# HGRN attention levels: two chunks in one matmul, the two triangles of one tile

## What was changed

The queries of a level are no longer written next to their own chunk's keys but into the row of the neighbouring chunk: chunk 2p of hZ holds the keys of chunk 2p and the queries of chunk 2p+1, and chunk 2p+1 the keys of 2p+1 and the queries of 2p. One matmul of the two gives the entries of chunk 2p on one side of the diagonal and those of chunk 2p+1, turned, on the other. A mask for both triangles gathers them into `hpair` (two tiles of 128 columns). At the end of the head the upper triangles go to the even chunks of `hattn`; TensorE turns the two tiles, and the upper triangles of the turned ones go to the odd chunks.

```diff
@@ constants
             m = (r[:, None] // (2 * h) == r[None, :] // (2 * h)) & (r[:, None] % (2 * h) < h) & (r[None, :] % (2 * h) >= h)
+            m = m | m.T
@@ TensorE, level
                     a, b = hkk[:, t * S:(t + 1) * S], hqq[:, t * S:(t + 1) * S]
+                    for c in range(TT):
+                        last = mm(w[:, c * P:(c + 1) * P], a[:, c * P:(c + 1) * P], b[:, c * P:(c + 1) * P],
+                                  start=True, stop=True)
                 else:
                     pe.wait_ge(sem("h_z"), 7 * t + l)
-                    a = b = hZ[:, l % 2, :]
-                for c in range(TT):
-                    last = mm(w[:, c * P:(c + 1) * P], a[:, c * P:(c + 1) * P], b[:, c * P:(c + 1) * P],
-                              start=True, stop=True)
+                    z = blocks(hZ[:, l % 2, :])
+                    for p in range(2):
+                        last = mm(w[:, p * P:(p + 1) * P], z[:, 2 * p, :], z[:, 2 * p + 1, :], start=True, stop=True)
                 last.then_inc(wk_done[2 + l % 2], 1)
+
+            def pair_turn(t):
+
+                pe.wait_ge(sem("h_pair"), t + 1)
+                turn_tile(("pt", t), 2, hpair, 2)
@@ TensorE, step 9 of a head
                     elif s == 9:
+                        pair_turn(t)
                         head_states(t)
@@ VectorE, gather
-                    free(nc.vector.copy_predicated(blocks(hattn), mask.bitcast(I32), blocks(ps[:, :])),
-                         ("level", t, l))
-                dve.drain()
+                    free(nc.vector.copy_predicated(blocks(hpair), mask.broadcast_to([P, 2, P]).bitcast(I32),
+                                                   blocks(ps[:, 0:2 * P])), ("level", t, l))
+                dve.drain()
+
+            def above_diagonal(t, odd, src):
+
+                into = hattn.rearrange("p (a o b) -> p a o b", a=2, o=2)[:, :, odd, :]
+                mask = C("neg").rearrange("p (a b) -> p a b", a=1).broadcast_to([P, 2, P])
+                return nc.vector.copy_predicated(into, mask.bitcast(I32), blocks(src))
@@ VectorE, nearest
+                def later(a, odd):
+                    return a.rearrange("p (a o n c) -> p a o n c", a=2, o=2, c=2 * half)[:, :, odd, :, half:]
...
                 TTop(halves(z, 0), halves(tile(hkk, t), 0), halves(e, 0), ALU.mult)
-                TTop(halves(z, 1), halves(tile(hqq, t), 1), halves(e, 1), ALU.mult)
+                for odd in range(2):
+                    TTop(later(z, 1 - odd), later(tile(hqq, t), odd), later(e, odd), ALU.mult)
                 dve.drain().then_inc(sem("h_z"), 1)
@@ VectorE, projections before the levels
+                if n == 0:
+                    nc.vector.memset(hpair, 0.0)
@@ VectorE, end of a head
                 gather(t, LEVELS - 1)
+                dve.drain().then_inc(sem("h_pair"), 1)
 
                 dve.wait_ge(sem("h_eb"), 2 * t + 2)
                 TTop(hZ[:, 2, :], tile(hqq, t), hE[:, 1, :], ALU.mult)
                 copy(s_eb, hE[:, 1, P - 1::P])
+                above_diagonal(t, 0, hpair)
                 dve.drain()
...
+                ps = wait_full(dve, ("pt", t))
+                free(above_diagonal(t, 1, ps[:, 0:2 * P]), ("pt", t))
                 ps = wait_full(dve, ("hs", t))
```

More of the change, by code:

```diff
@@ L272, in block_kernel @@
         hkt, hS = carve(early, at, 3, P), carve(early, at, 3, P)
+        hpair = carve(early, at, 2 * P)
         at = [r1]
@@ L1656, in gather @@
                 ps = wait_full(dve, ("level", t, l))
-                mask = C("lev", l).rearrange("p (a b) -> p a b", a=1).broadcast_to([P, TT, P])
+                mask = C("lev", l).rearrange("p (a b) -> p a b", a=1)
                 if l == 0:
@@ L1660, in gather @@
                         dve.wait_ge(wk_done[2], uses[("ho", t - 1)][1] + 1)
-                    free(TTop(blocks(hattn), blocks(ps[:, :]), mask, ALU.mult), ("level", t, l))
+                    free(TTop(blocks(hattn), blocks(ps[:, :]), mask.broadcast_to([P, TT, P]), ALU.mult), ("level", t, l))
                 else:
-                    free(nc.vector.copy_predicated(blocks(hattn), mask.bitcast(I32), blocks(ps[:, :])),
-                         ("level", t, l))
+                    free(nc.vector.copy_predicated(blocks(hpair), mask.broadcast_to([P, 2, P]).bitcast(I32),
+                                                   blocks(ps[:, 0:2 * P])), ("level", t, l))
                 dve.drain()
+            def above_diagonal(t, odd, src):
+                into = hattn.rearrange("p (a o b) -> p a o b", a=2, o=2)[:, :, odd, :]
+                mask = C("neg").rearrange("p (a b) -> p a b", a=1).broadcast_to([P, 2, P])
+                return nc.vector.copy_predicated(into, mask.bitcast(I32), blocks(src))
             def one_plus(rows, e, one_e, exp_done, one):
```

## The computation

```python
def step(state, inp):
    qc, kc, ic, gc = inp
    bcum = jnp.cumsum(gc, axis=2)
    diff = bcum[:, :, :, None, :] - bcum[:, :, None, :, :]
    decay = jnp.exp(jnp.where(causal[:, :, None], diff, -jnp.inf))
    attn = jnp.einsum('bhtd,bhsd,bhtsd->bhts', qc, kc, decay)
    intra = jnp.einsum('bhts,bhsv->bhtv', attn, ic)
    inter = jnp.einsum('bhtd,bhdv->bhtv', qc * jnp.exp(bcum), state)
    ...
```

## Where the time went without the edit

| what | value |
|---|---|
| time, median of 3 runs | 1946.58 us (1944.97 to 1946.78) |
| profiled execution: its time, its span | 1946.08 us, 1944.3 us |
| TensorE matmul busy | 1898.3 us, 98% of the span |
| TensorE weight load busy | 1561.9 us, 80% |
| VectorE busy | 1014.5 us, 52% |
| ScalarE busy | 1084.4 us, 56% |
| stretch 85 to 130 us: TensorE, VectorE, ScalarE busy | 44.88, 28.93, 21.31 of 45 us |
| stretch 130 to 175 us | 44.18, 29.50, 25.45 of 45 us |
| stretch 175 to 215 us | 39.75, 24.45, 22.94 of 40 us |
| stretch 215 to 255 us | 37.98, 29.59, 24.55 of 40 us |
| stretch 255 to 300 us | 41.52, 29.42, 27.59 of 45 us |
| stretch 400 to 800 us | 399.63, 146.55, 154.93 of 400 us |

### Its profile

The page is one execution under the profiler, slowest core; times in us unless marked ns, Lnnn a source line. Parts: engine busy times, 40 slices in busy tenths (PEclk is TensorE's granted clock), DMA queues, the critical chain, the costliest instruction groups (busy, mean ns, idle before and its releaser), DMA issues.

```text
span 1944.3 us, 26271 instructions
## 1 busy us (share of the span) xinstructions
PE 1898.3 (98%) x9382; PEld 1561.9 (80%) x9382; DVE 1014.5 (52%) x1637; ACT 1084.4 (56%) x1512; POOL 255.4 (13%) x299
## 2 busy tenths in 40 slices
PE   7999989999999999999989999999999989999998
PEld 6877778877888888878878888888788878888886
DVE  5466664435513232458888877688632273133134
ACT  7555566534433333454578997688574554344343
POOL 0100001110111111111111111111111101111110
PEclk9999999999999999999999999999999989999999
DMA  7854458853888889869877768877979839998884
GB/s 226 191 120 111 129 143 204 184 119 91 201 192 195 192 194 193 193 134 211 178 170 185 175 161 212 199 180 169 221 171 197 188 88 215 194 191 194 193 180 112
DMA packets 94346, 339.99 MB, mean 175 GB/s; under 512 B 10488, under 2 KB 10488, under 8 KB 93984
## 3 DMA queue, kind: packets, MB, share of 16 engines
q0 software_dynamic: 42480, 153.64, 43.7%
q1 hardware_dynamic: 47232, 169.14, 30.3%
q10 hardware_dynamic: 4528, 15.81, 2.3%
HBM read 334.27 MB, written 4.28 MB: 174 GB/s over the span
## 4 chain that ended last, share of the span: by engine, by line
PE 81%; DVE 10%; ACT 2%; DMA 2%; DVEq 2%; issue 2%; ACTq 1%; SPq 0%
PE bank L384 21%; PE bank L386 20%; PE bank L385 20%; DVE ssum L2042 5%; PE bank L495 2%; PE bank L497 2%; PE bank L496 2%; DMA wl<-in_weights 1%; PE work L512 1%; PE work L464 1%; PE bank L399 1%; PE bank L401 1%; PE bank L400 1%; DVE xt L2076 1%; PE work L762 1%
## 5 line engine op out<-in xcount | busy, mean ns | idle before, releaser
L958 ACT ACTIVATE wh<-raw 128x1024 fp32r<-128x1024 f32 x295 | 312.2, 1058 | 600.7 <-PE bank L386 535.0
L384 PE MATMUL bank<-XAh,wh 128*128 128x512 f32 x1392 | 549.2, 395 | 11.8 <-DVE XAl L1571 9.2
L386 PE MATMUL bank<-XAh,wl 128*128 128x512 f32 x1392 | 543.1, 390 | 0.0
L385 PE MATMUL bank<-XAl,wh 128*128 128x512 f32 x1392 | 542.7, 390 | 0.0
L938 POOL DMA_DIRECT2D wl<-in_weights x295 | 255.2, 865 | 1659.0 <-ACT wl L959 1622.6
L384 PEld LDWEIGHTS bank<-XAh,wh 128*128 128x128 f32 x1392 | 262.0, 188 | 69.7 <-issue 13.2
L959 ACT ACTIVATE wl<-raw 128x1024 fp32r<-128x1024 f32 x295 | 307.7, 1043 | 0.0
L386 PEld LDWEIGHTS bank<-XAh,wl 128*128 128x128 f32 x1392 | 261.9, 188 | 55.4
L385 PEld LDWEIGHTS bank<-XAl,wh 128*128 128x128 f32 x1392 | 262.1, 188 | 53.8 <-issue 0.7
L384 PE MATMUL bank<-XBh,wh 128*128 128x512 f32 x720 | 282.2, 392 | 0.4 <-DVE wl L1518 0.4
L385 PE MATMUL bank<-XBl,wh 128*128 128x512 f32 x720 | 280.6, 390 | 0.0
(11 more groups left out here) (354 smaller groups left out, 2130.4 us busy)
## 6 DMA issues: line engine op xcount, KB each, us to landing
raw<-in_weights SPq DMA_DIRECT2D x294, 512.0 KB, 6.4
wl<-in_weights POOLq DMA_DIRECT2D x287, 512.0 KB, 7.9
arena<-scratch ACTq DMA_DIRECT2D x20, 512.0 KB, 5.3
wraw<-in_weights SPq DMA_DIRECT2D x12, 512.0 KB, 7.3
raw<-in_weights SPq DMA_DIRECT2D x8, 384.0 KB, 3.6
wl<-in_weights POOLq DMA_DIRECT2D x8, 384.0 KB, 6.1
h<-in_xT SPq DMA_DIRECT2D x4, 512.0 KB, 7.4
spill<-cst ACTq DMA_DIRECT2D x8, 256.0 KB, 5.6
```

The costliest lines, as they stand in the source:

```text
L384: mm(bank[s][:, 0:w], hi, tile(X[0], k, w), start=(n == 0), stop=False)
L385: mm(bank[s][:, 0:w], hi, tile(X[1], k, w), start=False, stop=False)
L386: last = mm(bank[s][:, 0:w], lo, tile(X[0], k, w), start=False, stop=(n == len(kts) - 1))
L958: act_(wh[j % 4][:, :], raw[a % 2][:, :], ACT.Copy)
```

## Timing with the edit

The edit hardly moved the run time (-0.4%).

The changed kernel takes 1938.38 us (median of 6 runs, 1936.62 to 1940.11) against 1946.68 us for the kernel before in the same session; the ratio of the two is 0.996, 95% interval 0.995 to 0.9971. That is 8.3 us less. The profiled execution after took 1938.12 us, with a span of 1936.3 us.

The account below looks back on a forecast made before the run. The prediction took TensorE to set the pace in the HGRN stretch. Halved matmuls save 12.2 us, turns cost 1.2 and waits for VectorE 3.5, leaving 7.5 us: 1939 us, between 1935 and 1944.5 us.

Parts of the forecast that it names:

- a level saves 0.43 us of TensorE: Levels 1 to 7 of each head: two matmuls fewer halve a level's 0.87 us; 12.2 us over 28 levels.
- TensorE's turns of the two pair tiles: Two new turns per head, with their hand-over, hold TensorE about 0.3 us, 1.2 us in all.
- VectorE's sum: Merge falls from 0.74 to about 0.42 us; split queries' product and two new merges per head leave the total nearly unchanged.
- waits for VectorE take back 3.5 us: Heads 1 to 3, where VectorE also does the softmax: two or three of seven levels' savings per head become waits.
- Head 3: Counted with heads 1 and 2 as losing two or three of seven levels to waits, 3.5 us for the three.
- the wait before TensorE's turn of the softmax rows: TensorE already waits 0.68 us for VectorE's softmax row there; the level's saving turns into a longer wait.
- TensorE is busy after the levels: After the HGRN stretch TensorE stays busy, 399.63 of 400 us, so the gain should reach the end.
- the forecast sum: Level savings less turns less waits for VectorE: 12.2 - 1.2 - 3.5 = 7.5 us gained.

## Afterwards

### Why the prediction was right, and where a step missed

Forecast was 1939 us between 1935 and 1944.5 us; measured was 1938.38 us. The main cause of the gain is TensorE's time in the levels 1 to 7, in a stretch where TensorE had work nearly all the time (169.30 of 173.48 us). A head is counted here from the start of its level 0 on TensorE to that of the next head. With four matmuls a level put back and all the rest of the change kept, the kernel took 1945.74 us, ratio to the kernel before 1.0001 (0.9992 to 1.0011); with the matmuls halved in the kernel before and nothing else changed, it took 1939.09 us (ratio 0.9967, 0.9955 to 0.9978).

- It was forecast that a level saves 0.43 us of TensorE, 12.2 us in all. A level's start stands now 0.42 us before the next weight matmul, 0.87 us before the change: 0.45 us. Head 0, which has no softmax work beside it, took 3.00 us less with the matmuls halved alone, which is 7 times 0.43 us. TensorE's busy time in the four heads fell by 10.95 us with the matmuls halved alone, and by 10.3 us in the changed kernel with its turns. The price of a level held; of the sum of 12.2 us, 10.95 us shows as busy time.
- It was forecast that TensorE's turns of the two pair tiles cost 0.3 us a head, 1.2 us in all. In the changed kernel without the turn and without the merge of the turned tiles, the heads took 0.24, 0.24, 0.02 and 0.07 us less, 0.57 us together: half of the term. In heads 0 and 1 the price is nearly that of the forecast, and in the other two hardly any of it reached the end. In head 2 TensorE's time without work took it up (1.85 to 2.06 us).
- It was forecast that VectorE's sum stays nearly unchanged. Over the four heads it fell from 116.12 to 112.74 us, by 3%: the merge takes 0.450 us in place of 0.740, two products that take 0.49 us together stand in place of one of 0.420, and each head has two new merges of 0.45 us. Whether VectorE's part is worth nothing is open: of two kernels with halved matmuls and no turns, the one with the narrower merges took 0.9 us less in the four heads (165.57 and 166.47 us), but the intervals of their times overlap.
- It was forecast that waits for VectorE take back 3.5 us in heads 1 to 3, two or three levels in each. The amount came out, the place did not. Against the 2.70 us that head 0 gained, heads 1 and 2 gained only 1.14 and 0.81 us, 3.45 us less together, and head 3 lost nothing (2.69 us). So heads 1 and 2 lose about four levels' worth each. That VectorE holds TensorE there was shown by relieving VectorE at unchanged work of TensorE, with merges of 8 columns, an unsplit product and no merge into the even chunks: these two heads got 1.10 and 1.22 us shorter, heads 0 and 3 by 0.00 and 0.15 us. The remaining third of the loss stands beside waits for VectorE that are left in that kernel (1.7 us in two heads); that it would go with them is argued, not shown. Nor did this run tell VectorE's order from the amount of its work.
- Head 3 is the step that failed: the forecast put it with heads 1 and 2, as it has softmax work like them. In its stretch TensorE's time without work hardly grew (2.99 to 3.17 us). Its steps are longer, with four slices of weight matmuls for the next projection beside each of the levels where heads 1 and 2 have three, three and two. The program also has VectorE normalise the softmax rows there ahead of the last level's merge, and not behind it and the new merge into the even chunks; in the changed kernel TensorE comes to the turn of these rows without a wait for VectorE. The narrower merge may have its share too, as with the matmuls halved and the merges left wide head 3 gained 2.24 us and not 2.69. Which of these gives VectorE its room was not tested.
- It was forecast that the wait before TensorE's turn of the softmax rows grows by the level's saving. The wait of the weight load at that place in head 1 went from 0.68 to 1.30 us, and TensorE's matmuls, which were still at work for part of it, stood 0.25 us and now 0.86 us. With the matmuls halved and nothing else changed they stood 0.68 us there, with everything else changed and four matmuls 0.42 us. So 0.43 us of the growth are the shorter level, as forecast, and 0.17 us are VectorE's longer chain, in which the new merge of 0.45 us outweighs the narrower one.
- It was forecast that TensorE is busy after the levels and that the gain reaches the end. The four heads ended 7.6 us earlier and the span was 8.0 us shorter.

That the sum came so close is luck in one part: the loss of 1.2 us that was set for head 3 and did not come is nearly what heads 1 and 2 lost beyond their share. The four heads gained 7.34 us, and the forecast sum was 7.5 us.

### What to carry to other kernels

Where one engine has work all the time, work taken from it can be the gain, but each stretch has to be asked by itself how far the next engine is behind: here two of the three heads with a second job on VectorE gave back more than half of it, and the other two heads next to nothing. At a place where the first engine already waits for the other, a shorter step only lengthens the wait: 0.43 us of the 0.61 us by which one such wait grew came from that, and 0.17 us from new work put ahead of the awaited result. A merge that nobody needs yet could stand behind that result; this was not tried. To tell which half of a two-engine change pays, put one half back alone: the matmuls put back cost all of the gain, and with them back the rest of the change brought none.

### What the runs showed of the hardware that was not expected

Profiled executions of these kernels reach the first level between 84.92 and 86.32 us after the start, though little ahead of it differs: in the changed kernels one small memset and the first product of queries, which in three of them is split in two. That spread of 1.4 us is larger than several of the effects measured here; lengths of stretches between two anchors of one trace were steadier (31.53 us for head 0 in both kernels with the same TensorE work, the changed one and the one with VectorE relieved).
